# Which engine copies the turned softmax weights of blocks 2 and 3 out of PSUM

**Profiler page.** One profiled execution on the slowest core, in us unless ns is written; L12 is line 12 of the kernel. 1 busy time (PEld: TensorE's weight loads), 2 busy tenths in 40 slices (PEclk: granted clock), 3 DMA queues, 4 the chain that ended last, 5 costly groups with the idle time before them and its releaser, 6 DMA issues.

```text
span 1080.8 us, 12966 instructions
## 1 busy us (share of the span) xinstructions
PE 975.9 (90%) x4520; PEld 788.1 (73%) x4520; DVE 839.5 (78%) x742; ACT 576.7 (53%) x480; POOL 141.2 (13%) x168
## 2 busy tenths in 40 slices
PE   2577999999888994789999999999999999999975
PEld 2446888876666784578888888888888888888742
DVE  5677742547877356789989989999999999999866
ACT  0430222045655123367777777777777777777700
POOL 2301120022112342100000000000000000000012
PEclk9697999999989995799999999999999999999988
DMA  9887963364453514779999999999999999999615
GB/s 348 334 331 253 357 217 89 107 224 127 111 154 109 187 59 156 281 294 395 386 393 386 399 386 394 381 379 402 382 392 392 389 401 393 393 381 412 255 68 205
DMA packets 91260, 316.20 MB, mean 293 GB/s; under 512 B 7392, under 2 KB 7488, under 8 KB 91232
## 3 DMA queue, kind: packets, MB, share of 16 engines
q1 hardware_dynamic: 80144, 280.54, 69.4%
q0 software_dynamic: 7392, 25.80, 6.7%
q10 hardware_dynamic: 3696, 9.48, 2.2%
HBM read 290.08 MB, written 25.72 MB: 292 GB/s over the span
## 4 chain that ended last, share of the span: by engine, by line
PE 80%; DVE 9%; issue 3%; DMA 3%; ACT 3%; SPq 1%; POOL 0%; DVEq 0%; POOLq 0%; ACTq 0%
PE ps L972 70%; PE ps L1250 3%; DMA RAW_f<-in_w_mod_dram 2%; PE ps L986 1%; PE ps L1198 1%; PE ps L956 1%; DVE RAW_f L1465 1%; DVE RG_f L1342 1%; PE ps L1054 1%; DVE RE_f32r L1469 1%; PE ps L1026 1%; DVE RE_f32r L1470 1%; PE ps L1076 1%; ACT RAW_f L780 1%; DMA RAW_f<-expert_rows,dest 0%
## 5 line engine op out<-in xcount | busy, mean ns | idle before, releaser
L972 PE MATMUL ps<-SPLIT_f32r,RE_f32r 128*128 128x512 f32 x2576 | 614.5, 393 | 8.2 <-DVE RE_f32r L1734 8.2
L972 PEld LDWEIGHTS ps<-SPLIT_f32r,RE_f32r 128*128 128x128 f32 x2576 | 485.0, 189 | 109.1 <-issue 6.2
L1715 DVE TENSOR_TENSOR SPLIT_f32r<-RAW_f,SPLIT_f32r 128x2048 fp32r<-128x2048 f32 x204 | 464.3, 2290 | 51.2 <-ACT SPLIT_f32r L870 47.9
L870 ACT ACTIVATE SPLIT_f32r<-RAW_f 128x2048 fp32r<-128x2048 f32 x204 | 391.4, 1920 | 158.1 <-PE ps L972 158.1
L972 PE MATMUL ps<-RA_f32r,SPLIT_f32r 128*128 128x512 f32 x320 | 104.1, 405 | 15.9 <-DVE RQ_f32r L1417 12.2
L972 PEld LDWEIGHTS ps<-RA_f32r,SPLIT_f32r 128*128 128x128 f32 x320 | 62.7, 196 | 30.6 <-DVE SPLIT_f32r L1352 13.1
L697 ACT ACTIVATE SPLIT_f32r<-RAW_f 128x2048 fp32r<-128x2048 f32 x14 | 26.6, 1908 | 86.2 <-PE ps L972 47.6
L638 POOL COPY row_now<-row_idx 128x1 int32 (+1 forms) x17 | 7.9, 466 | 481.6 <-PE ps L1250 481.6
L972 PE MATMUL ps<-RE_f32r,SPLIT_f32r 128*128 128x512 f32 x160 | 64.4, 402 | 0.0
L1342 DVE SCALAR_TENSOR_TENSOR RG_f<-RAW_f,cond,RG_f 128x1024 f32<-128x1024 f32 x42 | 53.9, 1283 | 4.7 <-DMA RAW_f<-in_w_mod_dram 2.4
L1352 DVE TENSOR_TENSOR SPLIT_f32r<-RAW_f,SPLIT_f32r 128x2048 fp32r<-128x2048 f32 x12 | 27.5, 2290 | 27.5 <-ACT SPLIT_f32r L697 26.8
(11 more groups left out here) (244 smaller groups left out, 884.5 us busy)
## 6 DMA issues: line engine op xcount, KB each, us to landing
RAW_f<-in_w_gate_dram SPq DMA_DIRECT2D x68, 1024.0 KB, 7.2
RAW_f<-in_w_up_dram SPq DMA_DIRECT2D x68, 1024.0 KB, 7.5
RAW_f<-in_w_down_dram SPq DMA_DIRECT2D x68, 1024.0 KB, 7.1
RAW_f<-in_w_mod_dram SPq DMA_DIRECT2D x24, 1024.0 KB, 9.7
RAW_f<-in_w_in_dram SPq DMA_DIRECT2D x14, 1024.0 KB, 8.2
RQ_f32r<-qk_rows SPq DMA_DIRECT2D x40, 256.0 KB, 4.2
expert_rows<-RA_f ACTq DMA_DIRECT2D x18, 512.0 KB, 6.8
qk_rows<-RQ_f32r POOLq DMA_DIRECT2D x32, 256.0 KB, 6.0
```

The source lines that it names most:

```text
L870: act.activation(split_piece(n0 % SPLIT_SLOTS, 0), raw_piece(n0 % RAW_SLOTS), ACT.Copy).then_inc(S["split_h"], 1)
L972: ins = pe.matmul(out, lhs[a], rhs[b], start=first and n == 0, stop=last and n == 2)
L1715: dve.tensor_tensor(split_piece(n0 % SPLIT_SLOTS, 1), raw_piece(n0 % RAW_SLOTS), as_f32(split_piece(n0 % SPLIT_SLOTS, 0)), ALU.subtract).t ...
```

**Old kernel.**

| | before |
|---|---|
| time, median of 3 runs | 1080.0 us (1077.34 to 1080.46) |
| time of the profiled execution | 1082.57 us |
| its span | 1080.8 us |
| mean granted clock of TensorE | 0.952 |
| PE busy | 975.9 us (90%) |
| DVE busy | 839.5 us (78%) |
| ACT busy | 576.7 us (53%) |
| POOL busy | 141.2 us (13%) |
| chain that ended last | PE 80%, DVE 9%, issue 3%, DMA 3%, ACT 3% |
| L1483, DVE copies of turned weights | x32, 271/478/692 ns (min/median/max) |

**Reference program.**

```python
def block(args):                       # QBLOCK = 128 queries
    qb, Fb, start = args
    logits = jnp.einsum('bhqd,bhkd->bhqk', qb, k).astype(jnp.float32) * scale
    logits = logits + (Fb[..., :, None] - F[:, :, None, :])
    q_pos = start + jnp.arange(QBLOCK)
    causal = k_pos[None, :] <= q_pos[:, None]
    logits = jnp.where(causal, logits, -jnp.inf)
    p = jax.nn.softmax(logits, axis=-1)
    return jnp.einsum('bhqk,bhkd->bhqd', p.astype(v.dtype), v)
```

**Change tried.** ScalarE gets a function `turned` of its own and calls it for blocks 2 and 3 in each round: for block 2 behind the Exp of block 3, for block 3 behind the last stick Exp. VectorE no longer calls its `turned` for these blocks. Blocks 0 and 1 stay on VectorE.

```diff
@@ ScalarE
+            def turned(h, b):
+
+                act.wait_ge(S["t_up"], 4 * h + b + 1)
+                if b == 2 and h:
+                    act.wait_ge(S["fox_ready"], h)
+                act.activation(pT_block(b), ps[:, 2, 0:(b + 1) * P].rearrange("p (i n) -> p i n", n=P), ACT.Copy
+                               ).then_inc(S["pT_ready"], 1)
...
                 prob_exp(h, 3)
+                turned(h, 2)
                 stick(h, 2)
+                turned(h, 3)
@@ VectorE
                 row_max(h, 3)
-                turned(h, 2)
                 if first:
                     out_scaled(1, pair)
                 if second:
                     out_low(0, pair)
-                turned(h, 3)
```

**Estimate beforehand.** The prediction took TensorE to set the kernel's end, with the attention heads a chain through all engines; seven heads at 0.4 us add 2.8 us, 1080.0 + 2.8 = 1082.8 us, range 1080.2 to 1085.8.

**After the run.** New time over old: 1.0028, so close to no change.

| | before | after |
|---|---|---|
| median | 1081.39 us (1077.34 to 1083.43, 14 runs) | 1084.42 us (1082.36 to 1086.77, 14 runs) |
| time of the profiled execution | 1082.57 us | 1085.36 us |
| its span | 1080.8 us | 1083.6 us |
| mean granted clock of TensorE | 0.952 | 0.952 |

The ratio is 1.0028 with a 95% interval of 1.0018 to 1.0039: the change costs 3.0 us (1081.39 x 0.0028), a loss of little more than a quarter of a per cent. The prediction was 1082.8 us within 1080.2 to 1085.8, with 0.07 for faster, 0.53 for no difference and 0.40 for slower.

The account below looks back on a forecast made before the run.

Parts of the forecast that it names:

- What bounds the stage: Attention stage: heads run as one chain through all engines, without slack, so 0.4 us of delay per head passes through.
- VectorE's relief: VectorE in each head: losing two copies, about 1.2 us, shortens nothing on the chain.
- The rival path to a faster kernel: VectorE brings row maximum and scaled outputs 0.5 us earlier per head; kernel about 1079 us; chance of faster 0.07.
- The copy of block 3 on ScalarE costs nothing: Before the next head's first stick Exp: the copy's 0.7 us fits in ScalarE's 2.51 us of idle time, adding nothing.
- The cost of a round: Turn of block 3 waits for Exp and copy of block 2: 0.38 us, 0.4 us per head with the semaphore.
- The number of rounds: Seven of eight heads pay 0.4 us, 2.8 us in all; head 1 is excepted, its 0.53 us of slack swallowing it.
- The chances: Whole kernel, measured outcome: 0.07 for faster, 0.53 for no difference, 0.40 for slower.

**Why the prediction was right, and the two terms of its sum that were off.**

The main cause of the measured 3.0 us is one wait. The turn of block 3 on TensorE needs the PSUM bank that the copy of block 2 empties; the change put that copy behind the Exp of block 3 on ScalarE, so in rounds 2 to 7 the turn starts 0.45 us later, and 6 x 0.45 = 2.7 us. With that copy alone moved the kernel took 1084.46 us against 1080.97, ratio 1.0029, as with the whole change. With the copy made twice in that place, the turn starts another 0.51 us later in each round and the kernel took 1088.19 us against 1081.72. TensorE's clock does not explain the loss: among executions with the same mean granted clock of 0.952 the medians are 1081.8 us before (16) and 1084.5 us with that copy alone moved (5).

**What bounds the stage.** The prediction took a chain that runs through ScalarE's Exp of block 3, TensorE's turn of it, the next round's stick scores and VectorE's clamp. That held: the distance from one round's turn of block 3 to the next grew by 0.44 to 0.48 us in five of the six cases behind round 1 (a half-speed stretch of TensorE falls into the sixth), so nothing in a round makes the delay up.

**VectorE's relief.** It held that taking two copies from VectorE shortens nothing, as one ran under the Exp and the other in time that ends in a wait for TensorE. With only the copy of block 3 moved the kernel took 1080.82 us against 1080.97, ratio 0.9998: no gain. But the margin was smaller than the prediction's reading of it. It went by round 5, where VectorE waited 0.51 us ahead of the first clamp (2.43 after the change), and there TensorE ran at half speed. In round 3, at full clock, VectorE showed no wait before: its copy of block 3 ended (284.76 + 0.69 = 285.45 us) just as the clamp began (285.40). Relief gained nothing because TensorE's stick scores were ready no sooner: from turn to clamp it took 1.33 us before and 1.31 after, with the copy gone. The rival path to a faster kernel, row maxima and scaled outputs 0.5 us earlier, did not come about: ScalarE's Exp of block 3 still waited 0.88 us for the row maximum in rounds 3, 5 and 7, as before.

**The copy of block 3 on ScalarE costs nothing.** It held too: ScalarE's wait for the first clamp shrank from 2.51 to 0.66 us in round 5 and stayed a wait. The 2.51 us that the prediction read is long by the half speed as well; in round 3 it was 1.50 us, and 0.64 after.

**The cost of a round, forecast 0.4 us, was 0.45.** The term took 0.38 us for the copy out of the chain and rounded up for the semaphore. The chain of after gives the parts, round 3:

```profile
283.05 0.49 ACT RAW_f L818
283.55 0.14 issue
```

ScalarE's Exp ended at 283.16 (282.47 + 0.69) and the turn began at 283.68, 0.52 us later, where the kernel before had 0.06 us in this round (Exp 283.32 + 0.69, turn 284.07). The handover from the copy took 0.14 us, where that from the Exp took 0.04 to 0.06. In both kernels the turn waits for two semaphores, that of the Exp and that of the copy; after the change the one of the copy comes last. No run tells this from other causes, so the cause of the extra is open. The turn itself gives 0.03 us back, as its four matmuls took 0.63 us and not 0.66: 0.38 + 0.10 - 0.03 = 0.45.

The copy's slice is 0.48 us long but begins at 283.05, before the Exp's has ended at 283.16, so it ends only 0.37 us after it; its price is under its length. The Trainium skill, "Perfetto Trace Analysis", section "DVE / Act Engine Instruction", puts the reported end at the acknowledgement of the last write, after the next instruction may begin to fetch; by that rule such slices may overlap, and the trace agrees.

**The number of rounds, forecast seven, was six.** The prediction excepted round 1, where the Exp had 0.53 us of slack to the turn, and that held: the distance from round 0 to 1 stayed (13.61, then 13.56). It held with nothing to spare, as the copy's end is 0.15 us before the turn, which is what the handover takes. The prediction kept round 0, where in its trace the turn followed the Exp by 0.05 us (238.72 to 238.77). But in that execution TensorE ran at half speed at the start of round 0, which made the row maximum and so the Exp late. With only the copy of block 3 moved, and TensorE at full clock there, the Exp ended at 236.08 and the turn began at 236.85: TensorE's stick sums end last, and 0.77 us of slack swallow the copy. After the change the copy was done at 237.13 and the turn began at 237.51, without a wait shown, and from the turn of block 2 to that of block 3 it took 1.67 us in round 0 in both of these kernels. The step that was off is thus the count of rounds on the chain. That the sum came out is luck in part: the errors nearly cancel, 7 x 0.4 = 2.8 against 6 x 0.45 = 2.7.

**The chances.** The forecast loss of 0.26% is under half of the spread between single executions of the kernel before (1077.34 to 1083.43 us, 0.56%), so the chances of 0.53 for no difference and 0.40 for slower could not be far apart. The remaining 0.3 us between 2.7 and the measured 3.0 are within the interval (1.9 to 4.2 us).

**The single profiled pair misleads.** Its spans differ by 2.8 us, near the median's 3.0, but not by the six waits alone. At the turn of round 0 the kernel after was 1.26 us ahead (237.51 against 238.77), as it had no half-speed stretch there. From there to the turn of round 7 it lost 1.24 us (111.89 against 110.65): the waits cost 2.7, and a half-speed stretch cost the kernel before 1.89 us in rounds 5 to 6 and this one 0.47. The other 2.8 us came behind the loop, where TensorE ran at half speed from 349.4 us in the trace of after; eight matmuls of the value products took 4.47 us there and 2.42 before. That these parts sum up to the median's difference is chance.

**What to carry to other kernels.**

Before an operation is moved to a less busy engine, look at the place it gets in that engine's list: what it releases now waits for everything ahead of it there. Here VectorE was 78% busy in the stage, and still the copy belonged on it, since it ran under the Exp on ScalarE that the next turn had to await anyway. Where the load has to move, put the operation ahead of what the consumer also waits for: with the copy of block 2 ahead of the Exp the ratio was 1.0007 instead of 1.0028 (a loss of 1.1 us at equal clock), as ScalarE had idled 0.88 us for the row maximum in rounds 3, 5 and 7.

The Trainium skill, "Perfetto Trace Analysis", section "Optimizing Scalar/DVE Operations", says that if VectorE is saturated, offloading some work to ScalarE may make sense. In this stage VectorE was not saturated but one link of a chain (busy 93.0 of 120 us), and a relief of 5.3 us, with only the copies of block 3 moved, gained nothing (ratio 0.9998).

**What the runs showed of the hardware.**

Stretches of TensorE at the lower of its two levels, 1.2 of 2.4 GHz, did not fall in the same rounds in every profiled execution. The windows view of after, at round 7 (the clock is third from the end):

```profile
349.00:353.00 4.00, 3.60 (x8) 2.25 (x9) 0.00 (x0) 1.34 (x3) 0.00 (x0) 0.50 0.59 196
```

The turn of block 3, four matmuls, took 0.60 to 0.67 us at full clock, 1.05 to 1.12 us in these stretches, and 0.71 us once at the end of one. Behind round 0 they came up in rounds 3, 5 and 7 only, in which TensorE had idled 2.5 us for the Exp of block 2, yet not in all of them: with the whole change and with the copy of block 2 alone moved in rounds 5 and 7, with the copy of block 3 alone moved and with the copy of block 2 made twice in rounds 3, 5 and 7, in the kernel before and with the copy ahead of the Exp in round 5. A stretch lengthened the distance between turns by up to 1.9 us (16.31 us where 14.42 is usual, before, rounds 5 to 6). That is as much as four of the waits studied here, so only distances at full clock, or medians of many executions, can weigh a wait of 0.45 us.

The trace of before had one at the start of round 0: the two matmuls of the score products of block 2 (128x384) took 1.09 us there, and 0.65 us in the trace of after.
